# An attention and recurrence layer on eight cores: x, w_in and w_out stored slot by slot in memory

**Profiler page.** How to read it: one execution, slowest core, us unless ns; L and a number is a source line. 1 busy time by engine, 2 the same in 40 slices (tenths; PEclk the granted TensorE clock), 3 DMA queues, 4 the chain that set the end, 5 groups by cost and what they waited for, 6 DMA issues and landing times.

```text
span 625.6 us, 11833 instructions; the slowest of 8 cores (619.5 to 625.6 us)
## 1 busy us (share of the span) xinstructions
PE 506.8 (81%) x3488; PEld 241.9 (39%) x3488; DVE 437.7 (70%) x821; ACT 400.0 (64%) x662; POOL 136.5 (22%) x124
## 2 busy tenths in 40 slices
PE   0879697999999787899999985577688998988890
PEld 0335254544544443344444442233333343334330
DVE  1224556788988855688788885467878888887574
ACT  2334156576777846678888786458868878874542
POOL 6000010000000110011211122020113356356476
PEclk9989989899999969999999998568889999998996
DMA  9999959323135590000000006500040321322324
GB/s 136 159 181 167 211 131 184 86 67 112 61 113 81 113 141 2 1 2 2 2 1 2 1 2 126 76 2 2 0 137 2 111 93 69 110 93 69 136 101 168
DMA packets 29805, 50.79 MB, mean 81 GB/s; under 512 B 1456, under 2 KB 23600, under 8 KB 29616
## 3 DMA queue, kind: packets, MB, share of 16 engines
q0 software_dynamic: 19808, 17.83, 21.2%
q1 hardware_dynamic: 9936, 32.22, 15.2%
HBM read 56.86 MB, written 8.39 MB: 104 GB/s over the span
## 4 chain that ended last, share of the span: by engine, by line
PE 38%; ACT 20%; issue 14%; DVE 12%; DMA 11%; POOL 4%; another core or an unknown queue 1%; DVEq 1%; ACTq 1%; POOLq 0%; SPq 0%
PE pr L229 14%; PE ps L229 12%; DMA xt<-xT 5%; DMA stg<-tab 4%; PE pv L458 3%; ACT x L613 2%; DVE y L893 2%; ACT x L611 2%; ACT sig L615 2%; ACT px L577 2%; ACT x L617 2%; ACT lnb L695 2%; PE pv L304 2%; POOL s L1151 1%; DVE ke L920 1%
## 5 line engine op out<-in xcount | busy, mean ns | idle before, releaser
L229 PE MATMUL ps<-xt,w 128*128 128x512 bf16 x576 | 151.0, 410 | 0.0
L229 PE MATMUL pr<-xt,w 128*128 128x512 bf16 x384 | 93.1, 389 | 5.1 <-DMA w<-w_in 4.9
L229 PEld LDWEIGHTS ps<-xt,w 128*128 128x128 bf16 x576 | 57.9, 105 | 65.7 <-issue 18.6
L611 ACT ACTIVATE x<-ps,der 128x512 f32<-128x512 f32 x40 | 27.6, 689 | 67.3 <-PE ps L229 53.0
L1151 POOL TENSOR_TENSOR s<-yr,cm 128x384 bf16<-128x384 f32 x32 | 26.5, 827 | 142.0 <-DVE yr L967 142.0
L229 PE MATMUL pr<-w,xs 128*128 128x512 bf16 x160 | 38.7, 407 | 21.8 <-DMA w<-w_in 17.3
L577 ACT ACTIVATE px<-ps 128x928 f32<-128x928 f32 (+1 forms) x48 | 46.1, 960 | 11.2 <-PE ps L279 11.1
L229 PEld LDWEIGHTS pr<-xt,w 128*128 128x128 bf16 x384 | 34.7, 99 | 47.5 <-issue 12.2
L1164 POOL TENSOR_TENSOR lnb<-lnb,lnp 128x1024 f32<-128x1024 f32 x15 | 35.3, 2355 | 68.4 <-ACT lnb L695 68.4
L229 PE MATMUL pr<-w,xt 128*128 128x512 bf16 x192 | 46.0, 384 | 0.4 <-DVE vh L881 0.4
L769 DVE TENSOR_TENSOR vx<-pr,bva 128x512 bf16<-128x512 f32 x20 | 13.8, 691 | 40.6 <-PE pr L229 40.6
(11 more groups left out here) (124 smaller groups left out, 1021.6 us busy)
## 6 DMA issues: line engine op xcount, KB each, us to landing
stg<-tab SPq DMA_DIRECT2D x12, 896.0 KB, 5.6
w<-w_in POOLq DMA_DIRECT2D x8, 1024.0 KB, 15.9
lnb<-xN SPq DMA_DIRECT2D x16, 512.0 KB, 3.6
out<-lnb SPq DMA_DIRECT2D x15, 512.0 KB, 2.7
xt<-xT POOLq DMA_DIRECT2D x4, 1024.0 KB, 29.2
xt<-xT POOLq DMA_DIRECT2D x4, 512.0 KB, 12.1
w<-w_out POOLq DMA_DIRECT2D x2, 1024.0 KB, 13.9
vx<-vx SPq DMA_DIRECT2D x16, 120.0 KB
```

What stands on the lines that cost most here:

```text
L229: ins = e.matmul(out, lhsT=lhs(k), rhs=rhs(k), start=(k == 0), stop=(k == 7))
L611: e.activation(out=x, in_=BZ, func=AF.Exp, scale=-1.0, bias=dc(D_NZ + 4 * d + h)).then_inc(S["ae"], 1)
```

**Timings so far.**

| what | value |
|---|---|
| time, median of 3 runs | 625.52 us (624.78 to 657.07) |
| span of the profiled execution (slowest core) | 625.6 us |
| spans of the 8 cores | 619.5 to 625.6 us |
| PE (TensorE matmul) busy | 506.8 us, 81% |
| DVE (VectorE) busy | 437.7 us, 70% |
| ACT (ScalarE) busy | 400.0 us, 64% |
| GpSimd's DMA queue (q0) | 19808 packets, 17.83 MB, 21.2% of 16 engines |
| SyncE's DMA queue (q1) | 9936 packets, 32.22 MB, 15.2% of 16 engines |
| chain that ended last: DMA xt<-xT | 5% |
| chain that ended last: DMA stg<-tab | 4% |

**Computes.**

```python
def hybrid_layer(x, layer, w_in, b_in, rpb, lb_fwd_logits, lb_bwd_logits, hg_norm_gain,
                 w_out, b_out, ln_gain, ln_bias):
    h = jnp.einsum('btd,de->bte', x, w_in) + b_in        # x (2, 8192, 1024), w_in (1024, 4608)
    q_a, k_a, v_a, g_a, q_h, z_fwd, z_bwd, i_h, g_h = jnp.split(h, split_at, axis=-1)   # 512 columns each
    o_a = neighbourhood_attention(heads_a(q_a), heads_a(k_a), heads_a(v_a), rpb)
    o_a = o_a * jax.nn.silu(g_a)
    logf_f, k_f = hgrn2_forget(heads_h(z_fwd), lb_fwd_logits, layer)
    logf_b, k_b = hgrn2_forget(heads_h(z_bwd), lb_bwd_logits, layer)
    o_fwd = hgrn2_chunk_scan(qh, k_f, ih, logf_f)
    o_bwd = flip(hgrn2_chunk_scan(flip(qh), flip(k_b), flip(ih), flip(logf_b)))
    o_h = (o_fwd + o_bwd).transpose(0, 2, 1, 3)
    o_h = o_h * lax.rsqrt(jnp.mean(jnp.square(o_h), axis=-1, keepdims=True) + RMS_EPS)
    o_h = (o_h.reshape(B, T, D_HG) * hg_norm_gain).astype(x.dtype) * jax.nn.silu(g_h)
    y = jnp.einsum('bte,ed->btd', jnp.concatenate([o_a, o_h], axis=-1), w_out) + b_out
    r = (DEEPNORM_ALPHA * x + y).astype(jnp.float32)
    ...
    return ((r - mu) * lax.rsqrt(var + LN_EPS) * ln_gain + ln_bias).astype(x.dtype)
```

**Change tried.** The arrays are stored so that what a transfer brings to one partition is contiguous. `w_in` becomes 9 slots and `w_out` 2 slots of [128, 8, 512]; x becomes four whole groups of [128, 8, 512] (`xG`) and four half groups of [128, 8, 256] (`xE`) for the first and the last group. The tiles in SBUF, the order of the transfers, their sizes, their signals and all the computing stay as they are. Where a partition's share was eight rows of 2 KB (1 KB for a half group), it is one row of 16 KB (8 KB for a half group, and for each half of slot 0, which comes in two transfers of four k-tiles). The arrays are laid out ahead of the launch.

```diff
-    d_xT = nc.dram_tensor("xT", [DM, NTOK], F32, kind="ExternalInput").ap()
+    d_xG = nc.dram_tensor("xG", [4, 128, 8, 512], F32, kind="ExternalInput").ap()
+    d_xE = nc.dram_tensor("xE", [4, 128, 8, 256], F32, kind="ExternalInput").ap()
...
-    d_win = nc.dram_tensor("w_in", [DM, 4608], F32, kind="ExternalInput").ap()
-    d_wout = nc.dram_tensor("w_out", [DM, DM], F32, kind="ExternalInput").ap()
+    d_win = nc.dram_tensor("w_in", [9, 128, 8, 512], F32, kind="ExternalInput").ap()
+    d_wout = nc.dram_tensor("w_out", [2, 128, 8, 512], F32, kind="ExternalInput").ap()
...
-    win = d_win.rearrange("(k p) c -> p k c", p=128)
-    wout = d_wout.rearrange("(k p) c -> p k c", p=128)
-    xTv = d_xT.rearrange("(k p) t -> p k t", p=128)
...
             def loadw(slot, src, c0, sig, k0=0, k1=8):
-                e.dma_start(out=W[slot][:, k0:k1, :], in_=src[:, k0:k1, c0:c0 + 512]).then_inc(S[sig], 16)
+                e.dma_start(out=W[slot][:, k0:k1, :], in_=src[c0 // 512, :, k0:k1, :]).then_inc(S[sig], 16)
 
             def loadx(g, c0, c1, sig):
-                e.dma_start(out=XT[:, g, :, c0:c1], in_=xTv[:, :, g * 512 + c0:g * 512 + c1]).then_inc(S[sig], 16)
+                src = d_xG[g - 1] if 0 < g < 5 else d_xE[(g // 5) * 2 + c0 // 256]
+                e.dma_start(out=XT[:, g, :, c0:c1], in_=src).then_inc(S[sig], 16)
...
+    def slots(w):
+        return np.ascontiguousarray(w.reshape(8, 128, w.shape[1] // 512, 512).transpose(2, 1, 0, 3))
+    w_in0, w_out0 = slots(w_in0), slots(w_out0)
...
+        xk = xT.reshape(8, 128, 12, 256).transpose(2, 1, 0, 3)
+        xG = np.ascontiguousarray(xT.reshape(8, 128, 6, 512).transpose(2, 1, 0, 3)[1:5])
+        xE = np.ascontiguousarray(xk[[0, 1, 10, 11]])
```

More of the change, by code:

```diff
@@ L1092, in loadw @@
             def loadw(slot, src, c0, sig, k0=0, k1=8):
-                e.dma_start(out=W[slot][:, k0:k1, :], in_=src[:, k0:k1, c0:c0 + 512]).then_inc(S[sig], 16)
+                e.dma_start(out=W[slot][:, k0:k1, :], in_=src[c0 // 512, :, k0:k1, :]).then_inc(S[sig], 16)
             def loadx(g, c0, c1, sig):
-                e.dma_start(out=XT[:, g, :, c0:c1], in_=xTv[:, :, g * 512 + c0:g * 512 + c1]).then_inc(S[sig], 16)
+                src = d_xG[g - 1] if 0 < g < 5 else d_xE[(g // 5) * 2 + c0 // 256]
+                e.dma_start(out=XT[:, g, :, c0:c1], in_=src).then_inc(S[sig], 16)
             loadx(0, 256, 512, "xg0h")
-            loadw(0, win, 1024, "wv", 0, 4)
-            loadw(0, win, 1024, "wv", 4, 8)
+            loadw(0, d_win, 1024, "wv", 0, 4)
+            loadw(0, d_win, 1024, "wv", 4, 8)
             for g in range(1, 5):
@@ L1103, in _ @@
             loadx(5, 0, 256, "xg5l")
-            loadw(1, win, 512, "wk")
-            loadw(2, win, 0, "wq")
-            loadw(3, win, 1536, "wg")
+            loadw(1, d_win, 512, "wk")
+            loadw(2, d_win, 0, "wq")
+            loadw(3, d_win, 1536, "wg")
             e.memset(VX[:, 40 * 512:], 1.0).then_inc(S["ipool"], 1)
@@ L1117, in _ @@
                     e.wait_ge(S["av"], 20)
-                    loadw(0, win, 3584, "wi")
+                    loadw(0, d_win, 3584, "wi")
                 if u == 11:
                     e.wait_ge(S["ak"], 20)
-                    loadw(1, win, 2048, "wqh")
+                    loadw(1, d_win, 2048, "wqh")
                 if u == 13:
                     e.wait_ge(S["tabx"], 24)
-                    loadw(4, win, 2560, "wzf")
+                    loadw(4, d_win, 2560, "wzf")
                 if u == 14:
                     e.wait_ge(S["aq"], 16)
-                    loadw(2, win, 3072, "wzb")
+                    loadw(2, d_win, 3072, "wzb")
                     e.wait_ge(S["ag"], 16)
-                    loadw(3, win, 4096, "wgh")
+                    loadw(3, d_win, 4096, "wgh")
                 if u == 15:
@@ L1168, in _ @@
                     e.wait_ge(S["pz"], 20)
-                    loadw(4, wout, 0, "wo0")
+                    loadw(4, d_wout, 0, "wo0")
                     e.wait_ge(S["pq"], 16)
-                    loadw(1, wout, 512, "wo1")
+                    loadw(1, d_wout, 512, "wo1")
                 if n == 21:
@@ L1307, in _prep_inputs @@
         cst[:, C_TM:C_TM + NT] = ((tpos >= 0) & (tpos < SEQ)).astype(np.float32)
+        xk = xT.reshape(8, 128, 12, 256).transpose(2, 1, 0, 3)
+        xG = np.ascontiguousarray(xT.reshape(8, 128, 6, 512).transpose(2, 1, 0, 3)[1:5])
+        xE = np.ascontiguousarray(xk[[0, 1, 10, 11]])
         in_maps.append({
-            "xT": xT, "xN": np.ascontiguousarray(x[bb, t0:t0 + NLOC, :]), "w_in": w_in0, "w_out": w_out0,
+            "xG": xG, "xE": xE, "xN": np.ascontiguousarray(x[bb, t0:t0 + NLOC, :]), "w_in": w_in0, "w_out": w_out0,
             "bout": bout, "bva": bva, "bvh": bvh, "cst": cst, "lnp": lnp, "tab": tabs[s],
```

**After the run.** The kernel needs nearly the same time, 0.22% more.

| | before | after |
|---|---|---|
| time, median of 10 runs each | 624.57 us | 625.80 us |
| ratio of the times, 95% interval | | 1.0022 [1.0013, 1.0031] |

The change makes the kernel 0.2% slower, about 1.3 us. The execution that was profiled took 624.65 us, the shortest of its ten, with a span of 623.1 us on its slowest core. These are lines of the page after: the span, the engines, the two queues, and the shares of the chain of work that ended last.

The account below looks back on a forecast made before the run. The opening was taken as bound by arrivals on GpSimd's queue, the rest by the engines. TensorE's work moving up about 3.5 us and a 4.92 us wait shrinking to 2 or 3 save about 6: 625.5 - 6 = 619.5 us, range 609 to 627.

Parts of the forecast that it names:

- The larger packets move bytes faster: Opening loads on GpSimd's queue: rows of 8 or 16 KB instead of 2 KB win an estimated 5 to 12%.
- The fourth weight slot lands about 6 us earlier: Opening: at 8% faster loading, the last slot lands near 71.5 us in place of 77.7.
- The wait for the fourth slot: Opening: TensorE's 4.92 us stand until 77.68 us shrinks to 2 or 3 us.
- Everything after 90 us only moves up: After 90 us: engines set the limit, weights are asked for long before use, so the 6 us saving is kept.
- The other side named in the prediction: 55 to 107 us: bias tables and V copies wait behind 16 KB packets, third unit stalls, 640 us; 0.04 for over 2% slower.
- the gain in the sum: Whole kernel: about 6 us saved, from earlier opening loads and a shorter wait for the fourth slot.

**Why the prediction was wrong.**

The prediction was 619.5 us, 6 us saved, with a range of 609 to 627; the kernel became 0.2% slower, 1.0022 [1.0013, 1.0031], so the sign was wrong. That 625.8 us lies inside the range is due to its width.

**The larger packets move bytes faster: right.** It estimated 5 to 12% in the opening. The cost of a MB there fell by 8%, and in the first 55 us 7.81 MB arrived in place of 7.24, mean of the cores. The Trainium skill (DMA: Bandwidth & Descriptors, section Bandwidth) gives about 358 GB/s for each core when both cores of a memory domain stream. The trace stays below that: 157 GB/s written is 314 GB/s read before. By that page's figure, an estimate is that the rate could have risen by at most 14%.

**The fourth weight slot lands about 6 us earlier: right.** The gate block that waits for it started at 71.0 us in place of 77.6, mean of the cores. Its parts came out less well. The first slot was forecast near 16 us and came at 18.35 us on the slowest core, a microsecond later than before. The x groups were forecast 2 to 4 us earlier: on the slowest cores the first whole group came 1.7 us later (24.7 against 23.0) and the last 2.4 us earlier (45.5 against 47.9). The wait for the fourth slot was to shrink from 4.92 us to 2 or 3 and measured 1.35.

**Everything after 90 us only moves up: this is the step that failed.** It looked at TensorE's weights alone, which indeed were in time. It forgot the third bias table, which stood on SyncE's in-order queue behind 32 issues of V copies, about 0.8 us each. Before the change that line ended at 84.0 us and its table was not asked for until 89.4 us, when ScalarE had freed the staging tile, so the line cost nothing. The change brought the freeing of the tile forward to 81.6 us and not the line: that one starts when the last x group is in and ScalarE has turned the first table, at 53.5 us after and 55.9 us before, and it ended at 85.4 us. The third table was ready for ScalarE at 95.8 us, near the 95.3 us at which it was used before, and TensorE stood 7.8 us for it. The lead was 8.2 us at the first attention unit and nothing at the second (96.1 us after, 95.5 before).

**The main cause, shown.** The lead won in the opening was lost because the third bias table was issued behind the line of V copies, too late for its consumer. With that table issued ahead of the last eight copies (which then wait for the staging tile with it) and nothing else altered, the new layout took 622.9 us, 0.9945 [0.9921, 0.9970] of the kernel before, so 0.8% less than the new layout without the edit. The same edit in the kernel before made it 1.0022 [1.0007, 1.0037]. The loss is an interaction: a layout that makes one queue faster, and a line on another queue that was hidden by the slowness of the first.

**Two things made the late table later.** First, order. Two half groups of x, 0.5 MB each and needed only for the recurrence, are released by TensorE's progress, so they moved from 1.7 us behind the table to 2.2 us ahead of it. From 86 to 90 us on the slowest core GpSimd's queue got 990 packets through and SyncE's 23, which held up the last V copies, still ahead of the table on its queue. Held back until the table had landed, the halves left the second unit 3.4 us earlier (92.7 against 96.1 us), though most of this was lost again at the fourth table, and the time was 0.9998 [0.9977, 1.0018] of before. Second, the 16 KB rows of the weights slow the second bias table, and with it the V copies behind it: the table got 0.27 MB through from 59 to 61 us, where it got 0.54 with w_in left in rows of 2 KB, and the tenth copy behind it took 2.6 to 6.0 us to issue on every core, where the kernel before has no issue of a copy over 1.2 us. With w_in left in rows of 2 KB none took over 1.35 us, and the kernel was faster than with the whole change, 0.9971 [0.9957, 0.9984], although its fourth slot came 4.1 us later.

**The other side named in the prediction was half of the mechanism, and priced wrongly.** It said that packets of up to 16 KB would hold the engines, make the tables and V copies on the other queue wait and stall the third unit, and could bring 640 us, at a chance of 0.04 for over 2% slower. That wait came at the second bias table, whose rate the large packets halved, and at the copies behind it. The wait for the third table came from order instead: the halves ahead of it go in packets of 512 B, as before the change. And it stalled the second unit. The loss stayed small: what stood ahead of the table were two halves of 0.5 MB and the line of copies, and what was lost was the lead of 7 to 8 us and hardly more. The right reading would have set this against the gain in the sum, instead of keeping it as a rival of its own.

**Where the lead would have gone.** With the third table earlier and the x halves held until the fourth had landed, the recurrence stage started 7.1 us earlier in the new layout than in the old one with the same two edits (214.5 against 221.6 us), and the ratios to the kernel before were 0.9841 [0.9742, 0.9939] and 0.9917 [0.9869, 0.9964]; the first rests on two executions, 617.3 and 620.0 us. So in the traces a lead of the opening is not lost in any case; it was lost at the third table and, in part, at the fourth.

What stays open is why the balance falls on the slower side by 0.2%. The profiled execution, the shortest of ten, starts its recurrence 1.7 us earlier than before in the mean, and the slowest core differs from execution to execution. The low clock after the new idle stretch (0.50 from 96 to 103 us, seven matmuls in 3.19 us where eight took 1.90 us) is part of what the stall costs, but it wasn't measured by itself. That the larger rows hold up SyncE's issue was shown with w_in; whether x alone in rows of 2 KB would do better than the whole change wasn't tried.

**What to carry to other kernels.**

When a change speeds up one stage, list every transfer that the next stage needs, and for each write down what released it before: its tile, its data, or the issues ahead of it on an in-order queue. A transfer whose line was done only 5 us before it was asked for becomes the new limit when its consumer moves up by 7. Transfers triggered by an engine's progress move with it and can overtake those triggered by something else, so the small one with a deadline belongs ahead of the large ones without.

**What the runs showed of the hardware.**

- Two busy DMA queues shared the engines by packets rather than by bytes while a table of 7 KB packets was on one of them. From 59 to 61 us, 37 of its packets went beside 34 of up to 8 KB, and with w_in in rows of 2 KB 75 went beside 72 of 1 KB; the table's 2 us brought 0.27 MB in the one case and 0.54 in the other. The Trainium skill (DMA: Bandwidth & Descriptors, section Queues, rings and completion order) says that an engine takes turns between its queues, one whole packet at a time, and that such a packet is a group of some 9 to 17 descriptors. The even counts agree with turns that do not go by bytes; a packet of this profile is a single row, and how many rows make a turn is not shown here. From 86 to 90 us, 990 packets of 512 B went beside 23 of about 1 KB on the slowest core (1074 beside 249 on core 0); why those turns were so uneven is open.
- Issuing a DMA is not free of what lies ahead on its queue. The tenth V copy behind a table still under way took 2.6 to 6.6 us to issue on all 32 cores of the four kernels with the whole change, and 0.80 us on all 32 cores of the four in which w_in has rows of 2 KB.
- A contiguous row in memory isn't a large packet by itself. A transfer that was cut to 512 B rows in SBUF kept packets of that size: the x halves wrote 0.50 MB in 990 packets after the change, though each partition's 8 KB lay in one piece in memory.
